# Expert tiles turned by VectorE instead of TensorE, four tiles picked up front, and the experts in their natural order

**Profile.** One profiled execution on the slowest core, in us unless ns is written; L12 is line 12 of the kernel. 1 busy time (PEld: TensorE's weight loads), 2 busy tenths in 40 slices (PEclk: granted clock), 3 DMA queues, 4 the chain that ended last, 5 costly groups with the idle time before them and its releaser, 6 DMA issues.

```text
span 1615.9 us, 26870 instructions
## 1 busy us (share of the span) xinstructions
PE 1525.9 (94%) x10572; PEld 1092.3 (68%) x10573; DVE 903.3 (56%) x1538; ACT 387.8 (24%) x692; POOL 313.5 (19%) x317
## 2 busy tenths in 40 slices
PE   5999999999999899999999999999999989999992
PEld 2567567567567688888755557888875577777761
DVE  2456857847848889862277775565063143333324
ACT  4342522522422410000233235201110121111111
POOL 0205506506506600000000000000000023222222
PEclk9999999999999999999999999999999969999996
DMA  9803312302302367311111011224365168989984
GB/s 342 313 30 79 89 43 53 102 29 53 113 19 77 125 241 250 115 55 53 60 45 53 0 53 52 105 76 151 113 252 208 71 267 335 406 363 424 423 362 169
DMA packets 78046, 249.17 MB, mean 154 GB/s; under 512 B 8049, under 2 KB 17526, under 8 KB 71826
## 3 DMA queue, kind: packets, MB, share of 16 engines
q1 hardware_dynamic: 51984, 180.60, 29.3%
q0 software_dynamic: 14448, 49.49, 8.4%
q10 hardware_dynamic: 11538, 18.03, 4.2%
HBM read 225.94 MB, written 22.16 MB: 154 GB/s over the span
## 4 chain that ended last, share of the span: by engine, by line
PE 81%; DVE 11%; DMA 4%; issue 2%; ACT 1%; POOL 0%; ACTq 0%; DVEq 0%; POOLq 0%
PE psum L588 26%; PE psum L1285 9%; PE psum L520 9%; PE psum L1304 4%; PE psum L524 3%; PE psum L534 3%; PE psum L701 2%; PE psum L1096 2%; PE psum L978 2%; DMA arena<-exp_w_d 2%; PE psum L860 1%; PE psum L835 1%; DVE arena L2399 1%; DVE arena L2177 1%; PE psum L826 1%
## 5 line engine op out<-in xcount | busy, mean ns | idle before, releaser
L588 PE MATMUL psum<-arena 128*128 128x256 f32 x2128 | 472.9, 380 | 6.7 <-DVE arena L2067 3.4
L588 PEld LDWEIGHTS psum<-arena 128*128 128x128 f32 x2128 | 400.2, 190 | 75.3 <-issue 19.6
L1285 PE MATMUL psum<-arena 128*32 128x256 f32 x2816 | 166.9, 386 | 7.4 <-issue 3.4
L1285 PEld LDWEIGHTS psum<-arena 128*32 128x32 f32 x2816 | 113.8, 111 | 51.8 <-issue 15.1
L520 PE MATMUL psum<-arena 128*128 128x512 f32 x320 | 140.5, 592 | 0.0
L520 PEld LDWEIGHTS psum<-arena 128*128 128x128 f32 x320 | 59.2, 189 | 69.6 <-issue 69.3
L1995 DVE SCALAR_TENSOR_TENSOR arena<-arena 128x772 f32<-128x772 f32 (+1 forms) x96 | 101.9, 1062 | 3.4
L2799 DVE TENSOR_TENSOR arena<-arena,psum 128x128 f32<-128x128 f32 x44 | 17.6, 400 | 139.9 <-ACT arena L1839 139.9
L2916 POOL TENSOR_TENSOR arena<-arena 128x512 f32<-128x512 f32 x64 | 89.3, 1402 | 17.0 <-ACT arena L1607 16.8
L1304 PE MATMUL psum<-arena 128*32 128x256 f32 x1408 | 86.0, 379 | 1.4 <-DVE arena L2810 1.2
L2900 POOL TENSOR_TENSOR arena<-arena 128x512 f32<-128x512 f32 x32 | 45.1, 1409 | 217.9 <-ACT arena L1545 217.9
(11 more groups left out here) (416 smaller groups left out, 2212.9 us busy)
## 6 DMA issues: line engine op xcount, KB each, us to landing
arena<-exp_w_d SPq DMA_DIRECT2D x48, 2048.0 KB, 16.8
arena<-w_in_d SPq DMA_DIRECT2D x22, 2048.0 KB, 7.9
arena<-ada_w_d POOLq DMA_DIRECT2D x8, 2048.0 KB, 8.7
slots<-arena POOLq DMA_DIRECT2D x1, 9216.0 KB, 26.9
arena<-ada_w_d SPq DMA_DIRECT2D x4, 2048.0 KB, 20.4
arena<-decay_rows ACTq DMA_DIRECT2D x16, 512.0 KB, 6.8
arena<-ssd_proj_d SPq DMA_DIRECT2D x4, 2048.0 KB, 8.0
arena<-slots POOLq DMA_DIRECT2D x24, 256.0 KB, 9.1
```

The costliest lines, as they stand in the source:

```text
L588: ins = mmul(bank((name, at))[:, i * 256:(i + 1) * 256], held[:, k, i * P:(i + 1) * P], passed[:, k, :], start=(p in (1, 5, 6) and i == 0 ...
L1285: ins = mmul(psU[q * R:(q + 1) * R, 0:2 * HF].rearrange("r (w n) -> r w n", w=2), XT[:, k % 2, k // 2, :], by_q[:, :, k, q, :], start=(k = ...
```

**Old kernel.**

| | before |
|---|---|
| time, median of 3 runs | 1616.58 us (1614.7 to 1617.01) |
| the profiled execution's own time | 1617.55 us |
| its span | 1615.9 us |
| TensorE matmul busy (PE) | 1525.9 us, 94% |
| VectorE busy (DVE) | 903.3 us, 56% |
| ScalarE busy (ACT) | 387.8 us, 24% |
| GpSimd busy (POOL) | 313.5 us, 19% |
| mean granted TensorE clock | 0.978 |
| DMA | 249.17 MB, mean 154 GB/s |

**Task.**

```python
xl = xl + mod_l[2] * yl                              # x1, behind the mixers
hl = modulate(xl, norm2_g[l], mod_l[3], mod_l[4])    # RMSNorm, then scale and shift by channel
y = routed_moe(hl.reshape(-1, D), router_w, router_b, exp_w1[l], exp_w3[l], exp_w2[l])
xl = xl + mod_l[5] * y.reshape(hl.shape)
return rms_norm(xl, final_g)

def routed_moe(h, router_w, router_b, w1, w3, w2):
    scores = jax.nn.sigmoid((h @ router_w).astype(F32))
    sel = (scores + router_b.astype(F32)).reshape(-1, N_EXPERT_GROUPS, EXPERTS_PER_GROUP)
    best = jnp.argmax(jnp.sum(lax.top_k(sel, TOP_K)[0], axis=-1), axis=-1)   # one group a token
    # ... top-2 experts in that group; gate = their scores, normalised, 0 elsewhere
    out = jnp.zeros_like(h)
    for e in range(N_EXPERTS):
        he = jax.nn.silu(h @ w1[e]) * (h @ w3[e])
        out = out + gate[:, e:e + 1] * (he @ w2[e])
    return out
```

**Patch.**

`turn_x` is gone. ScalarE copies a tile's rows into `xq` with the channels permuted so that one VectorE transpose in 32x32 blocks yields the layout that `up` reads; VectorE then scales into a new buffer `x_mid` and shifts from there into `XT`, one tile ahead. `pick_x` picks one tile a call, with `marks` as the weights and the token rows as the moving side, for four tiles rather than two: tiles 0 and 1 ahead of the first `up`, tiles 2 and 3 behind it. A result row of a tile waits for the send four tiles back rather than for the one two back. The two sends of zero rows at the start are gone, and GpSimd issues each load of two tiles in four parts. The operations that work out the experts' order are gone: the first tile of each expert comes from one running sum over the experts as they are numbered, and SyncE loads the weights of expert `e` without a list. The functions that are only moved or renamed by this are left out of the diff.

```diff
@@ -58,6 +58,7 @@
 BATCH = 2
 RING = 2 * BATCH
 AHEAD = 4
+PICKED = 4
...
-        XT = alloc(DQ // P, NQ, ROWS_A_TILE)
+        XT = alloc(KD, ROWS_A_TILE)
+        x_mid = alloc(KD, ROWS_A_TILE)
...
-        seat_of = alloc(NE)
-        seat = alloc(NE)
-        order_i = alloc(NE).bitcast(I32)
-        pair = [view(top[0] - D - 3 * NE + n * NE * NE, (NE, NE)) for n in range(2)]
+        marks = junk2[:, 0:TL * PICKED * ROWS_A_TILE].rearrange("p (t s) -> p t s", t=TL)
         xrow = yo.rearrange("p t d -> p (t d)")[:, 0:AHEAD * BATCH * DQ]
         sg = alloc(HF)
         hg = alloc(HF)
         xq = alloc(DQ)
         heT = alloc(NQ, ROWS_A_TILE)
-        marks = xq.rearrange("p (t s) -> p t s", t=TL)
-        places = heT.rearrange("p q r -> p (q r)")[:, 0:2 * ROWS_A_TILE]
+        marks_too = x_mid.rearrange("p k r -> p (k r)").rearrange("p (t s) -> p t s", t=TL)
+        places = heT.rearrange("p q r -> p (q r)")[:, 0:PICKED * ROWS_A_TILE]
...
-            psX = open_(pe, ("X",), 1, 2, 3)
+            psX = [open_(pe, ("X", 0), 1, 2, 3), open_(pe, ("X", 1), 1, 4, 5), warm, open_(pe, ("X", 3), 1, 7, 8)]
             psD = open_(pe, ("D",), 1, 3, 4)
 
-            def pick_x():
+            def pick_x(n):
 
                 pe.wait_ge(S_("x1_normed"), TL)
-                pe.wait_ge(S_("marked"), 1)
-                by_tile = psX[:, :].rearrange("p (n i r q) -> p n i r q", n=2, i=DQ // P, q=NQ)
-                for k in range(KD):
-                    for t in range(TL):
-                        ins = mmul(by_tile[:, :, k % 2, :, k // 2], yo[:, t, k * P:(k + 1) * P],
-                                   marks[:, t, :].rearrange("p (n r) -> p n r", n=2),
-                                   start=(k == 0 and t == 0), stop=(k == KD - 1 and t == TL - 1))
-                ins.then_inc(S_("x_turned"), 1)
-
-            def turn_x():
-                for i in range(DQ // P):
-                    for c in range(NQ):
-                        ins = mmul(psX[c * R:(c + 1) * R, i * P:(i + 1) * P],
-                                                  xq[:, i * P + c * R:i * P + (c + 1) * R], ident, start=True, stop=True)
-                ins.then_inc(S_("x_turned"), 1)
+                pe.wait_ge(S_("marked"), 1 + n // 2)
+                for t in range(TL):
+                    for q in range(NQ):
+                        ins = mmul(psX[n][q * R:(q + 1) * R, 0:DQ], marks[:, t, n * R:(n + 1) * R],
+                                   yo[:, t, q * DQ:(q + 1) * DQ], start=(t == 0), stop=(t == TL - 1))
+                ins.then_inc(S_("x_picked"), 1)
 
             def up(p, j):
 
@@ -1283,14 +1273,8 @@
                 for k in range(KD):
                     for q in range(NQ):
                         ins = mmul(psU[q * R:(q + 1) * R, 0:2 * HF].rearrange("r (w n) -> r w n", w=2),
-                                   XT[:, k % 2, k // 2, :], by_q[:, :, k, q, :], start=(k == 0), stop=(k == KD - 1))
+                                   XT[:, k, :], by_q[:, :, k, q, :], start=(k == 0), stop=(k == KD - 1))
                 ins.then_inc(S_("u_full"), 1)
-                if isinstance(j, int) and j == 0:
-                    pe.sem_inc(S_("x_turned"), 1)
-                    return
-                pe.wait_ge(S_("xq_ready"), j + 2)
-                pe.sem_inc(S_("pe_passed"), 1)
-                turn_x()
 
...
-            pick_x()
+            pick_x(0)
+            pick_x(1)
             pe.wait_ge(S_("tiles_known"), 1)
             hi = bound(1, 2)
             pe.wait_ge(S_("w_in0"), 48)
             up(0, 0)
+            pick_x(2)
+            pick_x(3)
             with pe.Fori(1, hi) as j:
                 tile(0, j, 0)
             with pe.Fori(0, NE // NW) as trio:
...
-            sp.wait_ge(S_("order_known"), 1)
...
-                nth = sp.value_load(order_i[0:1, e:e + 1] if isinstance(e, int) else order_i[0:1, bass.ds(e, 1)],
-                                    min_val=0, max_val=NE - 1)
                 sp.wait_ge(S_("u_full"), used)
-                weights(nth, p, UP)
+                weights(e, p, UP)
                 sp.wait_ge(S_("down_full"), used)
-                weights(nth, p, DOWN)
+                weights(e, p, DOWN)
...
-                run(yo[:, t, :].rearrange("p (k c) -> p k c", k=KD), xr[:, t, :].rearrange("p (c k) -> p k c", k=KD), ACT.Copy,
+                run(yo[:, t, :].rearrange("p (q k c) -> p q k c", q=NQ, k=KD), xr[:, t, :].rearrange("p (q c k) -> p q k c", q=NQ, k=KD), ACT.Copy,
                     scale=small[:, 24 + t:25 + t]).then_inc(S_("x1_normed"), 1)
+            def picked_row(j):
+
+                act.wait_ge(S_("x_picked"), j + 1)
+                if j:
+                    act.wait_ge(S_("x_turned"), j)
+                run(xq, bank(("warm",) if j == 2 else ("X", j))[:, 0:DQ], ACT.Copy).then_inc(S_("xq_ready"), 1)
+
+            def x_row(j):
+
+                act.wait_ge(S_("x_turned"), PICKED - 1 + j)
+                act.wait_ge(S_("xrow_in"), ((j + 1) // BATCH) * (16 * NQ))
+                run(xq, xrow[:, bass.ds(((PICKED - 1 + j) & (AHEAD * BATCH - 1)) * DQ, DQ)], ACT.Copy).then_inc(S_("xq_ready"), 1)
+
+            def gate(j):
+
+                act.wait_ge(S_("u_full"), j + 1)
...
+            picked_row(0)
+            picked_row(1)
             act.wait_ge(S_("tiles_known"), 1)
             n = act.value_load(first_tile_i[0:1, NE:NE + 1], min_val=1, max_val=XTILES - 4)
...
+            picked_row(2)
+            picked_row(3)
             with act.Fori(1, n) as j:
...
-                act.wait_ge(S_("x_turned"), j + 2)
-                x_row(j + 2)
+                x_row(j)
...
-            rest = NE - NW
-            step(v.scalar_tensor_tensor(cnt, total, float(NE), r_("first16"), ALU.mult, ALU.add))
-            v.tensor_tensor(over, total.unsqueeze(2).to_broadcast([P, NE, more]),
-                            r_("filled_tiles")[:, 1:].unsqueeze(1).to_broadcast([P, NE, more]), ALU.is_gt)
-            step(v.tensor_tensor(pair[0][:, 0:rest, 0:rest], cnt[:, NW:].unsqueeze(2).to_broadcast([P, rest, rest]),
-                                 cnt[:, NW:].unsqueeze(1).to_broadcast([P, rest, rest]), ALU.is_gt))
-            v.tensor_reduce(ntile, over, AX.X, ALU.add)
-            step(v.tensor_reduce(seat_of[:, NW:], pair[0][:, 0:rest, 0:rest], AX.X, ALU.add))
-            step(v.tensor_scalar(cnt[:, NW:], seat_of[:, NW:], -2.0, float(2 * rest - 1), ALU.mult, ALU.add))
-            step(v.scalar_tensor_tensor(seat_of[:, NW:], seat_of[:, NW:], 2.0, cnt[:, NW:], ALU.mult, ALU.min))
+            step(v.tensor_tensor(over, total.unsqueeze(2).to_broadcast([P, NE, more]),
+                                 r_("filled_tiles")[:, 1:].unsqueeze(1).to_broadcast([P, NE, more]), ALU.is_gt))
+            step(v.tensor_reduce(ntile, over, AX.X, ALU.add))
             square = [P, NE, NE]
-            step(v.tensor_tensor(pair[0], seat_of.unsqueeze(2).to_broadcast(square), seat_of.unsqueeze(1).to_broadcast(square), ALU.is_gt))
-            step(v.scalar_tensor_tensor(pair[0], ntile.unsqueeze(1).to_broadcast(square), 2.0, pair[0], ALU.add, ALU.mult))
-            step(v.tensor_reduce(cnt, pair[0], AX.X, ALU.add))
-            step(v.tensor_scalar(cnt, cnt, float(ROWS_A_TILE), -1.0, ALU.mult, ALU.add))
+            step(v.tensor_tensor_scan(first_tile[:, 1:NE + 1], twos, ntile, 0.0, ALU.add, ALU.add))
+            step(v.tensor_scalar(cnt, first_tile[:, 0:NE], float(ROWS_A_TILE), -1.0, ALU.mult, ALU.add))
...
-            n_places = [P, TL, 2 * ROWS_A_TILE]
-            v.tensor_tensor(marks, share[:, 0, :].unsqueeze(2).to_broadcast(n_places),
-                            places.unsqueeze(1).to_broadcast(n_places), ALU.is_equal).then_inc(S_("marked"), 1)
-            dve.wait_ge(S_("marked"), 1)
-
-            step(v.tensor_tensor(pair[0], seat.unsqueeze(2).to_broadcast(square), seat_of.unsqueeze(1).to_broadcast(square), ALU.is_equal))
-            step(v.tensor_tensor(pair[1], pair[0], ntile.unsqueeze(1).to_broadcast(square), ALU.mult))
-            v.tensor_tensor(pair[0], pair[0], seat.unsqueeze(1).to_broadcast(square), ALU.mult)
-            step(v.tensor_reduce(ntile, pair[1], AX.X, ALU.add))
-            step(v.tensor_tensor_scan(first_tile[:, 1:NE + 1], twos, ntile, 0.0, ALU.add, ALU.add))
+            half = 2 * ROWS_A_TILE
+            chosen = lambda i: share[:, i, :].unsqueeze(2).to_broadcast([P, TL, half])
+            places_of = lambda n: places[:, n * half:(n + 1) * half].unsqueeze(1).to_broadcast([P, TL, half])
+            v.tensor_tensor(marks[:, :, 0:half], chosen(0), places_of(0), ALU.is_equal).then_inc(S_("marked"), 1)
+            v.tensor_tensor(marks_too, chosen(1), places_of(1), ALU.is_equal)
+            step(v.tensor_tensor(marks[:, :, half:2 * half], chosen(0), places_of(1), ALU.is_equal))
+            v.tensor_tensor(marks[:, :, half:2 * half], marks[:, :, half:2 * half], marks_too, ALU.add).then_inc(S_("marked"), 1)
+            dve.wait_ge(S_("marked"), 2)
+
```

(205 more changed lines are left out.)

**Predicted.** TensorE and weight transfers nearly tie in the expert stage; with turns gone, transfers decide. The last down product ends near 1566 against 1585.9, the 30 us tail stays: 1616.6 - 20 = 1597 us, range 1584 to 1610.

**Effect.** Run time went up by 0.79%.

| | before | changed |
|---|---|---|
| median of 5 runs | 1616.58 us (1614.7 to 1620.82) | 1628.51 us (1627.61 to 1631.05) |
| ratio, 95% interval | 1 | 1.0079 (1.0061 to 1.0097) |
| span of the profiled execution | 1615.9 us | 1625.3 us |

The change makes the kernel 12 us slower, by 0.8%. The page of the changed kernel first; the last line is the queue that carries the weights (packets, MB, share of the time of 16 DMA engines).

A forecast was written before the change was run, and what follows sets the result against it.

The forecast's parts named there:

- the weight stream would run at 423 GB/s, as before: Expert stage: full DMA engines at 423 GB/s move about 93 MB in 220 us, so the last weights land near 1550.
- The natural order costs little: Experts loaded as numbered: little cost while transfers are full; two large ones together stop the stream 10 to 15 us.
- The forecast's own way to be slower, about 1625 us: Expert stage: weight stream stops, small experts starve TensorE, a large expert last (16 us), early start lost; slower 0.04.
- The early start: Ahead of the tiles: fewer VectorE operations and short picks start the first up product near 1309 instead of 1321.97.
- The loop without turns: Expert loop: the 0.44 us turn goes, 19 us over 43 tiles; VectorE's extra transpose fits beside the products.
- The model of the stage: Expert stage: TensorE runs ahead and transfers decide; last weights land near 1550, last down product ends near 1566.

**Why the prediction was wrong.**

The kernel became slower, by a ratio of 1.0079 (1.0061 to 1.0097), where 1597 us was forecast. The main cause is the new form of the row loads: GpSimd fills 32 partitions with each of four transfers where it filled 128 with one, and while such loads are in flight the expert weights that share the DMA engines go slower. With only this undone the changed kernel took 1603.2 us, ratio 0.9921 (0.9902 to 0.9939); with only this done, the kernel before took 1639.8 us, ratio 1.0155. That is 25 us in the one kernel and 23 in the other. The rest of the change gains 14 us (1603.2 against 1616.8), which the loads more than undo. (Either kernel leaves the channels of a tile in a wrong order, with the same bytes, tiles and waits; with the load of the kernel before cut in four so that the order stays right, 32 partitions each, the time was 1641.6 us against 1618.3.)

- **The step that failed: the weight stream would run at 423 GB/s, as before.** The prediction saw that transfers would decide, and took the rate over from a stretch of the kernel before. The change touches that rate. Between 1500 and 1550 us the DMA engines of the changed kernel were full (share 1.01) at 381 GB/s; with the one load put back they were full at 426. The last weight packet ended at 1579.8 us in the changed kernel and at 1555.2 us with the one load: some 25 us later, as much as the load's form costs. The prediction had 1550, and no term at all for the row loads, which move the same bytes in either form. A smaller part of the miss is that 423 is the rate of a full stretch: over 1350 to 1550 us the kernel before moved 408 GB/s and the changed kernel with one load 406, each with a stop of the stream of over five us.
- **What it is about those loads.** In the kernel before, four loads of 32 partitions that read whole rows cost 23 us (ratio 1.0144), and four loads of 128 partitions, half the columns of one tile each, cost 3 (1.0021). So it is the 32 partitions written, not the number of transfers and not the quarter rows in DRAM. The sends to DRAM read 32 partitions each in all of these kernels, and beside them alone a weight packet (the 16 KB pieces in which the weights move) stays at 626 ns in the changed kernel; beside a load alone it takes 748. The Trainium skill, SBUF — State Buffer, section "Door 1: The DMA port swizzle", says that 32 partitions reach only 8 of the 16 ports by which DMA gets at the on-chip memory. No run here shows a port; that the loads over 32 partitions slow the weights would go with a crowd on some ports, but the sends, which read 32 partitions too, slow nothing. The mechanism below the partitions stays open.
- **The waits of TensorE follow from it in part.** With the one load, its wait for weights fell from 20.5 to 10.8 us and the wait of its down products for result rows to be taken over and sent from 15.8 to 3.7 us, together 21.8 of the 25 us.
- **The natural order costs little: right.** With the alternating order put back the changed kernel took 1630.3 us (ratio 1.0089 against 1.0079), and with the one load as well 1601.7 against 1603.2. No difference between the orders shows beside intervals of some 4 us. Putting the order back brings its VectorE operations back too, so a gain of some us by the order could hide behind their cost; a large one could not.
- **The forecast's own way to be slower, about 1625 us: near the measured 1628.5 by luck.** It was to come from large experts side by side that stop the weight stream for 10 to 15 us and from small ones that starve TensorE behind them. Behind 1345 us the longest time without a weight packet in flight was 4.3 us in the changed kernel and 5.5 us in the kernel before, and with the alternating order back the time did not fall.
- **The early start: right, and larger than said.** The first up product was forecast near 1309 us and started at 1306.7, and it took 3.66 us where the prediction let it keep a low clock. The third was to end near 1330 us and ended at 1322.5. The long pick of the kernel before ran at a granted clock of 0.50 (1.2 GHz) from 1307 to 1321 us; in the changed kernel the clock was 1.00 (2.4 GHz) from 1303 to 1322 us, through the short picks and the first products.
- **The loop without turns: right.** In the changed kernel with one load a tile in the middle of the chain is 3.45 + 1.73 us of TensorE, without the 0.44 of the turn, and VectorE's added transpose did not stop it.
- **The sum without the missed term.** 1603.2 us with the one load lies 6 us above the forecast of 1597 and inside its range of 1584 to 1610, and not by errors that cancel: the last weights ended at 1555.2 us for a forecast of 1550, the last down product at 1570.8 for 1566. The model of the stage was sound, except that a transfer's shape was taken to be free.

**What to carry to other kernels.**

When a stage lives by a transfer stream, price every change in the shape of the small transfers that run beside it, not only their bytes: here loads that were 6% of the bytes (18 of 256 KB in the 81.5 MB of 200 us before), cut to fill 32 partitions each, took all transfers together from 408 GB/s to 377 over those 200 us in the kernel before, and from 406 to 361 in the changed one. A DMA share near 1 says that the engines are occupied, not that they move at their best (here it was 1.01 at 426 GB/s and at 381); read the GB/s beside it, in slices short enough to see single transfers. If a layout wants 32-partition groups, look for one that a load over all 128 partitions can fill, or set the loss of rate against the work that the layout saves.

**What the runs showed of the hardware that was not expected.**

- Loads from DRAM that fill 32 partitions slow the 16 KB packets of another queue: beside such a load alone these took 741 to 796 ns in the four kernels that have them. Beside loads of the same bytes over 128 partitions they took 632 to 636 ns with one load, and 639 ns when it was cut in four by columns.
- It is a matter of direction: stores of the same size and shape, which read 32 partitions, leave those packets at 616 to 638 ns in all eight kernels. Why is not shown.
- Two tiles picked by 128x32 weights over 256 columns took 3.66 us in all, at a granted clock of 1.00, behind a wait of 1.1 us. By 128x128 weights they took 13.88 us, behind a wait of 3.3 us, at a granted clock of 0.50 although TensorE was busy for 13.87 of 14 us, and the first product behind that pick still took 6.37 us.
